# Gate columns of one chunk computed inside the triangular inverse and the recurrence, with another order of work around the first softmax

## The edit

Gate chunk 1 now fills levels 1 to 3 faster (two slices of the contraction, `ks`, in a level instead of one), and gate chunk 2 follows it: its slices 0 to 3 in levels 3 to 5, slices 4 to 7 behind the second and third step of the recurrence. The gate chunks behind the recurrence each move up one place. The banks of the gates are assigned by a table, and the projection's banks with them. VectorE splits GATE[3] at the end of the inverse; it goes from the scores straight to the choice of keys, with `out_low` between its rounds, and splits GATE[6] before the masked logits of tile 0, GATE[7] behind the maxima of tile 0 and PROJ[0][0] behind those of tile 1. ScalarE copies the outputs of gate 2 and gate 6 and takes their sigmoids later, the last three gates' behind the exponentials. The matmuls are the same in number and shape.

```diff
--- before.py
+++ after.py
@@ -415,7 +415,8 @@
             return list(range(8))[by_keys(j)[1]]
 
 
-        PROJ_BANK = (((6, 2), (4, 0)), ((0, 2), (4, 6)))
+        GATE_BANK = (7, 6, 7, 7, 6, 7, 6)
+        PROJ_BANK = (((4, 2), (6, 0)), ((0, 2), (4, 6)))
         RO_ORDER = (0, 2, 3, 4, 5, 1)
         PLEP_BANK = (6, 7, 0, 1)
 
@@ -689,8 +690,8 @@
             def gate_out(G, c, dst, ev):
 
                 act.wait_ge(w_used, G[c] + 1)
-                act.activation(dst[:, 2 * c:2 * c + 2, :], split3(bank(6 + c % 2), 2),
-                               ACT.Copy).then_inc(ev, 1)
+                b = GATE_BANK[c] if G is GATE else 6 + c % 2
+                act.activation(dst[:, 2 * c:2 * c + 2, :], split3(bank(b), 2), ACT.Copy).then_inc(ev, 1)
                 if c < 7:
                     ahead(G[c + 1])
 
@@ -701,7 +702,7 @@
 
                 act.wait_ge(w_used, GATE[c] + 1)
                 for k in range(2):
-                    m = act.activation(gate[:, 2 * c + k, :], split3(bank(6 + c % 2), 2)[:, k, :], ACT.Sigmoid,
+                    m = act.activation(gate[:, 2 * c + k, :], split3(bank(GATE_BANK[c]), 2)[:, k, :], ACT.Sigmoid,
                                        bias=gate_bias(2 * c + k))
                 m.then_inc(s_gate_ev, 1)
 
@@ -780,12 +781,14 @@
                     act.wait_ge(s_dinv, 2 * (n - 1) + t + 1)
                     act.activation(inv_t[:, t].rearrange("p a b -> p (a b)"), bank(4 + t),
                                    ACT.Copy).then_inc(s_inv, 1)
+                if n == 3:
+                    act.wait_ge(w_used, GATE[1] + 1)
+                    act.activation(gate[:, 2:4, :], split3(bank(6), 2), ACT.Copy).then_inc(s_gate_ev, 1)
+                if n == 4:
+                    ahead(GATE[2])
                 if n == 2:
                     act.activation(z_tok[:, :, Z_Z:Z_Z + 512], z_tok[:, :, Z_Z:Z_Z + 512],
                                    ACT.Silu).then_inc(s_zs, 1)
-            act.wait_ge(w_used, GATE[1] + 1)
-            act.activation(gate[:, 2:4, :], split3(bank(7), 2), ACT.Copy).then_inc(s_gate_ev, 1)
-
             def new_values_in(c):
 
                 t, rows_c = at_chunk(c)
@@ -803,11 +806,13 @@
                 act.wait_ge(s_wt_ps, c)
                 act.activation(w_t[:, c - 1].rearrange("p a b -> p (a b)"), bank(c)[:, 0:256], ACT.Copy,
                                scale=-1.0).then_inc(s_wt, 1)
-            ahead(GATE[2])
             for c in range(1, 4):
                 new_values_in(c)
                 delta_out_in(c - 1)
+            act.wait_ge(w_used, GATE[2] + 1)
+            act.activation(gate[:, 4:6, :], split3(bank(7), 2), ACT.Copy).then_inc(s_gate_ev, 1)
             delta_out_in(3)
+            ahead(GATE[3])
 
             def out_high(n, first_bank):
 
@@ -824,7 +829,6 @@
                                ACT.Copy).then_inc(s_ro, 1)
             act.wait_ge(s_ors, 1)
             act.activation(nrm[:, :, 0:8], nrm[:, :, 0:8], ACT.Sqrt).then_inc(s_orr, 1)
-            gate_out(GATE, 2, gate, s_gate_ev)
             for j in range(6):
                 act.wait_ge(s_rel_ps, j + 1)
                 t, hs = by_keys(j)
@@ -835,12 +839,12 @@
             act.wait_ge(s_gate_ev, 3)
             for c in range(6):
                 act.activation(gate[:, c, :], gate[:, c, :], ACT.Sigmoid, bias=gate_bias(c)).then_inc(s_gate, 1)
-            for c in range(4, 7):
+            for c in range(4, 6):
                 gate_sigmoid(c)
                 ahead(GATE[c + 1])
 
-            def exps(prb, src, scale, base):
-                for t in range(NT):
+            def exps(prb, src, scale, base, ts=range(NT)):
+                for t in ts:
                     act.wait_ge(s_nmx, base + t + 1)
                     for h in range(HEADS):
                         act.activation(prb[:, t, h, 0:P * (t + 1)], src(t, h), ACT.Exp,
@@ -859,8 +863,13 @@
                     act.activation(o_hi[:, 4 + 2 * b:6 + 2 * b, :], split3(bank(2 + b), 2),
                                    ACT.Copy).then_inc(s_pv_hi, 1)
 
+            exps(prob, lambda t, h: prob[:, t, h, 0:P * (t + 1)], HD ** -0.5, 0, (0,))
+            gate_out(GATE, 6, gate, s_gate_ev)
+            exps(prob, lambda t, h: prob[:, t, h, 0:P * (t + 1)], HD ** -0.5, 0, (1,))
+            act.wait_ge(s_gate_ev, 7)
+            for c in range(12, 14):
+                act.activation(gate[:, c, :], gate[:, c, :], ACT.Sigmoid, bias=gate_bias(c))
             last_gate_sigmoid()
-            exps(prob, lambda t, h: prob[:, t, h, 0:P * (t + 1)], HD ** -0.5, 0)
             ahead(PROJ[0][0])
             prob_tiles(prob_t, 0)
             act.dma_start(p_tok, p_2[0, 0].rearrange("(t p) d -> p t d", p=P)).then_inc(s_p, 16)
@@ -1309,9 +1318,11 @@
 
             def gate_chunk(G, c, ev, ks=None):
 
-                if c >= 2:
+                if G is GATE and c in (2, 3):
+                    pe.wait_ge(ev, (1, 3)[c - 2])
+                elif c >= 2:
                     pe.wait_ge(ev, c - 1)
-                b = split3(bank(6 + c % 2), 2)
+                b = split3(bank(GATE_BANK[c] if G is GATE else 6 + c % 2), 2)
                 weights_still(G[c], [b[:, 0, :], b[:, 1, :]], h_hi, h_lo, None, ks)
 
             def turn_y(js):
@@ -1447,13 +1458,15 @@
                 pe.wait_ge(s_inv0, t + 1)
                 start_of_inverse(t)
 
+            LEVEL_GATES = (((1, (3, 4)),), ((1, (5, 6)),), ((1, (7,)), (2, (0,))), ((2, (1, 2)),), ((2, (3,)),))
             for n in range(1, len(C_LEVELS)):
                 for t in range(NT):
                     pe.wait_ge(s_invd, 2 * (n - 1) + t + 1)
                     if n >= 2:
                         pe.wait_ge(s_prod, 2 * (n - 2) + t + 1)
                     product(t)
-                gate_chunk(GATE, 1, s_gate_ev, (n + 2,))
+                for c, ks in LEVEL_GATES[n - 1]:
+                    gate_chunk(GATE, c, s_gate_ev, ks)
                 if n == 1:
                     pe.wait_ge(s_at, 2)
                 for t in range(NT):
@@ -1519,7 +1532,7 @@
                                   v_new[rows_c, t, HD * h:HD * h + HD], start=(c == 0 and h == 0), stop=(h == HEADS - 1))
                 m.then_inc(s_o_ps, 1)
 
-            pe.wait_ge(s_gate_ev, 1)
+            pe.wait_ge(s_gate_ev, 2)
             solved_values(0, 1)
             for c in range(1, 4):
                 t, rows_c = at_chunk(c)
@@ -1541,6 +1554,8 @@
                 if c == 1:
                     solved_values(2, 3)
                 out_of_values(c)
+                if c < 3:
+                    gate_chunk(GATE, 2, s_gate_ev, range(2 * c + 2, 2 * c + 4))
 
             def turn_out(o, first_bank):
 
@@ -1569,7 +1584,7 @@
                             src = ik_dup[:, t].rearrange("p a b -> p (a b)")
                         m = pe.transpose(split3(bank(j), 2)[:, c, P * t:P * t + P], src, ident[:, :])
                 m.then_inc(s_ro_ps, 1)
-            gate_chunk(GATE, 2, s_gate_ev)
+            gate_chunk(GATE, 3, s_gate_ev)
             pe.wait_ge(s_ro, 6)
             def both_parities(left, right, sig, first_only=False):
 
@@ -1587,11 +1602,10 @@
                     yield j
 
             list(both_parities(lambda h: ro_t[:, 6 + h // 2, :], lambda h: ro_t[:, 10, :], s_rel_ps))
-            gate_chunk(GATE, 3, s_gate_ev)
+            gate_chunk(GATE, 4, s_gate_ev)
             pe.wait_ge(s_on, 1)
             pe.wait_ge(s_rel, 6)
             turn_out(o_tok, 0)
-            gate_chunk(GATE, 4, s_gate_ev)
             gate_chunk(GATE, 5, s_gate_ev)
             pe.wait_ge(s_o_ready, 2)
             list(both_parities(lambda h: ro_t[:, h // 2, :], lambda h: ro_t[:, 4 + h // 4, :], s_log_ps))
@@ -1607,10 +1621,8 @@
                     pe.matmul(o, hi[:, k, cols], h_lo[:, k, :], start=False, stop=False)
                     m = pe.matmul(o, lo[:, k, cols], h_hi[:, k, :], start=False, stop=(k == KD - 1))
                 m.then_inc((s_last_gate, w_used)[c], 1)
-            pe.wait_ge(s_last_gate, 2)
-            project(PROJ, 0, 0, 0, (2, 3), False)
-            pe.wait_ge(s_gate_ev, 8)
-            project(PROJ, 0, 0, 0, (0, 1), True)
+            pe.wait_ge(s_msk, 6)
+            project(PROJ, 0, 0, 0)
 
             def turn_probs(prb, base, js=range(6)):
                 for j in js:
@@ -1635,8 +1647,8 @@
                                               start=(s == 0), stop=(s == t))
                     m.then_inc(s_pv_ps, 1)
 
-            pe.wait_ge(s_msk, 6)
             turn_probs(prob, 0, range(2))
+            pe.wait_ge(s_gate_ev, 8)
             project(PROJ, 0, 1, 0, range(2))
             turn_probs(prob, 0, range(2, 6))
             project(PROJ, 0, 1, 0, (2,))
@@ -2240,6 +2252,8 @@
                     dve.wait_ge(s_tok_ev, N_TOK_BLK)
                 elif n < len(C_LEVELS) - 1:
                     rope((n - 2) // 2, n % 2)
+                else:
+                    ahead(GATE[1])
 
             dve.wait_ge(s_eg, 2)
             dve.wait_ge(s_zero, 1)
@@ -2311,14 +2325,13 @@
```

(12 more changed lines are left out.)

## What the kernel has to compute

```python
D_MODEL, SEQ, CHUNK = 1024, 256, 64          # one batch
def first_block(x, ...):
    h = rmsnorm(x, norm1_g[l])
    parts = split_cols(h @ w_in[l])           # q, k, v, z, beta, alpha, b_q, b_k, b_v, i_q, i_k, i_w, gate_a, gate_b
...
    o_a = gated_delta_rule(aq, ak, av, g, beta)                 # chunks of 64: triangular inverse, then a recurrence
    o_a = rmsnorm(o_a, a_norm_g[l]) * jax.nn.silu(parts["a_z"].reshape(b, s, A_HEADS, A_DV))
...
    o_b = dsa_attention(bq, bk, bv, iq, ik, iw)                 # relu scores, the 64 best keys of a query, softmax over them
    gate_a = jax.nn.sigmoid(parts["gate_a"] + b_gate[l][:D_MODEL])
    gate_b = jax.nn.sigmoid(parts["gate_b"] + b_gate[l][D_MODEL:])
    merged = gate_a * (o_a @ w_proj_a[l]) + gate_b * (o_b @ w_proj_b[l])
    x = x + merged @ w_out[l]
    x = x + hier_moe(rmsnorm(x, norm2_g[l]), ...)               # 16 experts, 2 per token
    return rmsnorm(x, final_norm_g)

def reference(x, ...):
    return second_block(first_block(x, ...), ...)               # the second block is untouched by the change
```

## Where the time went without the edit

| | |
|---|---|
| time, median of 3 runs | 877.19 us (876.97 to 877.27) |
| the profiled execution | 877.5 us, span 875.8 us |
| granted TensorE clock | 0.999 of full speed |
| PE busy | 859.4 us (98%) |
| VectorE (DVE) busy | 616.4 us (70%) |
| ScalarE (ACT) busy | 489.9 us (56%) |
| chain that ended last | PE 91%, DVE 5%, ACT 2%, DMA 1%, issue 1% |

### One profiled run, no edit

How to read it: one execution, slowest core, us unless ns; L and a number is a source line. 1 busy time by engine, 2 the same in 40 slices (tenths; PEclk the granted TensorE clock), 3 DMA queues, 4 the chain that set the end, 5 groups by cost and what they waited for, 6 DMA issues and landing times.

```text
span 875.8 us, 16638 instructions
## 1 busy us (share of the span) xinstructions
PE 859.4 (98%) x7250; PEld 793.5 (91%) x7250; DVE 616.4 (70%) x754; ACT 489.9 (56%) x594; POOL 43.1 (5%) x84
## 2 busy tenths in 40 slices
PE   8999989998999999999999999999999999999997
PEld 8998979998889899999989878999989999999976
DVE  6889666888858855478888897886565655555455
ACT  5567645747437753377767654767555443443344
POOL 8400000000000000000000000131000000000000
PEclk9999999999999999999999999999999999999999
DMA  8846210424209974579975444363266655555511
GB/s 249 297 165 215 97 52 3 145 97 157 97 1 334 382 284 160 188 261 369 358 271 206 161 152 145 97 221 116 99 196 219 209 192 193 192 187 179 203 57 49
DMA packets 89449, 158.85 MB, mean 181 GB/s; under 512 B 7464, under 2 KB 61216, under 8 KB 85408
## 3 DMA queue, kind: packets, MB, share of 16 engines
q1 hardware_dynamic: 88144, 154.90, 51.2%
q10 hardware_dynamic: 1232, 2.88, 0.9%
HBM read 155.67 MB, written 2.10 MB: 180 GB/s over the span
## 4 chain that ended last, share of the span: by engine, by line
PE 91%; DVE 5%; ACT 2%; DMA 1%; issue 1%; DVEq 0%
PE ps L1125 11%; PE ps L1130 10%; PE ps L1126 10%; PE ps L1192 8%; PE ps L1198 8%; PE ps L1193 8%; PE ps L1690 4%; PE ps L1686 4%; PE ps L1685 4%; PE ps L1779 2%; PE ps L1781 2%; PE ps L1780 2%; DVE w_lo L1997 1%; PE ps L1422 1%; PE ps L1879 1%
## 5 line engine op out<-in xcount | busy, mean ns | idle before, releaser
L1997 DVE TENSOR_TENSOR w_lo<-raw,w_hi 128x2048 fp32r<-128x2048 f32 (+2 forms) x148 | 333.5, 2259 | 133.4 <-ACT w_hi L583 132.2
L583 ACT ACTIVATE w_hi<-raw 128x2048 fp32r<-128x2048 f32 (+2 forms) x148 | 277.4, 1880 | 86.1 <-PE ps L1198 30.7
L1125 PE MATMUL ps<-h_hi,w_hi 128*128 128x256 f32 x688 | 169.2, 286 | 0.0
L1126 PE MATMUL ps<-h_lo,w_hi 128*128 128x256 f32 x688 | 167.1, 283 | 0.0
L1125 PEld LDWEIGHTS ps<-h_hi,w_hi 128*128 128x128 f32 x688 | 131.7, 191 | 1.6 <-issue 0.9
L1126 PEld LDWEIGHTS ps<-h_lo,w_hi 128*128 128x128 f32 x688 | 131.8, 192 | 0.4
L1192 PE MATMUL ps<-w_hi,h_hi 128*128 128x512 f32 (+1 forms) x240 | 94.5, 394 | 0.1
L1193 PE MATMUL ps<-w_hi,h_lo 128*128 128x512 f32 (+1 forms) x240 | 92.6, 386 | 0.0
L1130 PE MATMUL ps<-h_hi,w_lo 128*128 128x256 f32 x688 | 91.0, 283 | 0.0
L1130 PEld LDWEIGHTS ps<-h_hi,w_lo 128*128 128x128 f32 x688 | 86.3, 192 | 0.0
L1685 PE MATMUL ps<-w_hi,arena_rounded 128*128 128x256 f32 x320 | 78.7, 285 | 0.2
(11 more groups left out here) (496 smaller groups left out, 1380.8 us busy)
## 6 DMA issues: line engine op xcount, KB each, us to landing
raw<-in_w_in SPq DMA_DIRECT2D x35, 1024.0 KB, 5.0
raw<-in_w_exp_up SPq DMA_DIRECT2D x16, 1024.0 KB, 4.9
raw<-in_w_exp_down SPq DMA_DIRECT2D x16, 1024.0 KB, 4.9
raw<-in_w_exp_gate SPq DMA_DIRECT2D x15, 1024.0 KB, 5.6
raw<-in_w_ffn_gate SPq DMA_DIRECT2D x11, 1024.0 KB, 5.1
raw<-in_w_ffn_up SPq DMA_DIRECT2D x11, 1024.0 KB, 5.2
raw<-in_w_ffn_down SPq DMA_DIRECT2D x11, 1024.0 KB, 4.9
raw<-in_w_out SPq DMA_DIRECT2D x8, 1024.0 KB, 5.0
```

Source lines behind the costliest of these rows:

```text
L583: act.activation(w_hi[:, j % SPL, 0:kt * n], raw[:, j % RAW, 0:kt * n], ACT.Copy).then_inc(w_high, 1)
L1125: pe.matmul(o, hi[:, k, cols[c]], a_hi[:, k, :], start=begins(c, k), stop=False)
L1126: pe.matmul(o, hi[:, k, cols[c]], a_lo[:, k, :], start=False, stop=False)
L1997: dve.tensor_tensor(w_lo[:, j % SPL, 0:kt * n], raw[:, j % RAW, 0:kt * n], w_hi[:, j % SPL, 0:kt * n].bitcast(F32), sub).then_inc(w_ready, 1)
```

## Measured

The kernel needs nearly the same time, 0.27% more.

The changed kernel takes 879.73 us (median of 11 executions, 878.45 to 881.41), the kernel before 877.26 us in the same comparison (876.95 to 878.27): ratio 1.0027, 95% interval 1.0019 to 1.0036. The forecast was 875.8 us and a range of 873.0 to 878.3.

The account below looks back on a forecast made before the run. It took TensorE to bound the kernel, so only filled idle time could save: -1.7 (levels) - 2.7 (wait for probabilities) + 3.0 (new wait for GATE[7]) = -1.4 us, giving 875.8 us, range 873.0 to 878.3.

Parts of the forecast that it names:

- The levels absorb 1.7 us: In the inverse's levels, four more slices (2.9 us) meet 3.7 us of issue gaps; only about 1.7 us absorbed.
- The recurrence absorbs nothing: In the recurrence, another 2.9 us of slices fills no idle time: state ready at 146.04 us, PE's next step at 146.10.
- VectorE begins the choice of keys 8 us earlier: Around the softmax, the choice starts right behind the scores, some 8 us earlier, not after a split ending at 181.4.
- GATE[7] is split 27 us after the relevance matmuls begin: Behind the relevance matmuls, PE finishes gate 6 after about 24 us, GATE[7] is split after 27: 3 us new idle time.
- An idle microsecond costs a microsecond: Implied in the sum over TensorE's waits: idle time filled, vanished or new counts one for one, with no clock term.
- The way to the other side: 879.2 us: GATE[3]'s load lengthens the recurrence's issue gaps and GATE[7]'s wait reaches 5 us: 879.2 us; slower by over 0.2% had 0.20.
- vanished wait for probabilities: Around the softmax, PE's 2.7 us wait for the normalised probabilities disappears, counted as -2.7 us.

## Review

### Why the prediction was wrong

**The main cause.** The change took 5.8 us of TensorE's filler work (gate chunk 2) from behind the recurrence while VectorE's chain there became the limit: recurrence, head norms, scores, choice of keys, split of GATE[6], first masked logits and maxima, split of GATE[7]. The moved work also made that chain start later, by 3.5 us. So TensorE stood at gate 6 and gate 7 without their low weights for 2.9 and 1.5 us, and behind the longer wait its clock was low. Undoing only the move of the matmuls, with the new order kept, gave 874.5 us against 877.6 of the kernel before (ratio 0.9967, 0.9955 to 0.9979), with no such wait and a clock of 0.999 or more. VectorE took as long there from the start of the relevance matmuls to the end of GATE[7]'s split, 29.8 us against 30.0; the difference is that TensorE had 5.8 us more to do meanwhile. Undoing only the new order gave 1.0012 (1.0003 to 1.0022); both together are 1.0027 (1.0019 to 1.0036). If the parts added up, both together would be 0.9967 + 0.0012 = 0.9979; the 0.48% that is missing, 4.2 us (by the intervals some 2.6 to 5.8), is an estimate of what they cost each other. VectorE's early split of GATE[3] stood in both partial kernels, and what it does alone was not measured.

**The steps, one by one.**

- *The levels absorb 1.7 us.* Right in kind, a little small: slices worth 5.8 us delayed the transposes behind the recurrence by 3.5 us (152.66 to 156.15), so 2.3 us were filled: 1.8 us of issue gaps, which shrank from 3.7 to 1.9 us, and a wait of 0.5 us for the first state, which the sum did not have. In the traces of the five other kernels with the same slices 0.6 to 2.9 us were filled, so the agreement is no closer than that.
- *The recurrence absorbs nothing, as its state is ready just when TensorE takes the next step.* Right, though a step that starts 0.06 us behind its state could also end a wait; what tells is that 16 matmuls of the step before keep TensorE busy from 145.07 to 146.1. From the first state step to those transposes TensorE took 10.9 us before (141.73 to 152.66) and 14.0 us after (142.15 to 156.15), 3.1 us more for 2.9 us of slices.
- *VectorE begins the choice of keys 8 us earlier.* It was 6.5 us, 175.1 against 181.6.
- *GATE[7] is split 27 us after the relevance matmuls begin, which leaves 3 us of idle time.* This is the step that failed. It took 30.0 us (164.45 to 194.47), where TensorE at full clock would have been there after 24.4, so the term that was put at 3 us came to 5.8 us: waits of 4.5 us and 1.3 us in which the matmuls between them ran slowly. Two things were missing on VectorE's side. Between the two splits I named only the mask of 1.3 us, but the maxima of tile 0 stand there too, another 1.3 us (190.85 to 192.19). And I let the scores follow directly on the relevance matmuls, and did not follow VectorE's chain back over the head norms. There it waited 3.6 us, until 163.2, for a square root that ScalarE did behind the split of GATE[5] (1.9 us), six evictions (2.8 us) and a table load (1.3 us). With that split put behind the root the chain measured 28.1 us, and the kernel came to 1.0006 (0.9997 to 1.0016) in place of 1.0027 (1.0019 to 1.0036). The Trainium skill, "ScalarE: Activation LUTs", section "What ACT_TABLE_LOAD costs", gives about 1283 ns for such a load and a drain of about 1380 ns with it. The trace agrees on the load, 1.28 us, and shows no drain: the evictions end 0.02 us before the load and the root begins 0.01 us behind it.
- *An idle microsecond costs a microsecond.* This was implied, as the sum had no term for the clock. Behind the 2.9 us wait the granted clock was 0.57 on the mean of 3.4 us, and the 16 matmuls of gate 6's low half took 3.40 us instead of 2.08. In this execution that cost nothing on top, as gate 7 could not begin before its split ended at 194.47. It costs time where the low clock outlasts the waits: in the kernel with ScalarE's split behind the root, TensorE waited 2.8 us ahead of gate 7, and from gate 7's start to the projection's end it took 14.2 us instead of 11.6. In the eleven executions of the changed kernel the times were 878.45 to 879.86 us at a granted clock of 0.996 to 0.998 and 880.87 to 881.41 us at 0.993 and 0.994. With matmuls of no use put into the two waits the clock stayed at 0.999 or more, and the ratio was 1.0014 (1.0005 to 1.0023) in place of 1.0027; the intervals overlap and these executions still spread over 2.1 us, so a cost of 1.1 us by the clock is likely and not shown. The Trainium skill, "TensorE: Matmul & The Clock Gate", section "The HAM clock gate (the "warmup" mystery)", says that recent activity of the array sets its clock, with only two levels. The trace agrees, with 0.50 through 4.8 us behind two waits of 1.0 and 2.8 us in the kernel with the later split, and 1.00 in every stretch read without such a wait before it.
- *The way to the other side: 879.2 us.* This way had a wait for GATE[7] of 5 us and longer issue gaps in the recurrence, and a slowdown of over 0.2% had a chance of 0.20. The time was nearly that, by one half of the story, and that it came so near is in part luck. The wait for low weights was the cost (4.5 us in all); the other half, a load that collides with the small matmuls of the recurrence, is not in the trace, which lists no wait in the recurrence.

**The sum, by the trace.** Filled idle time -2.3 (forecast -1.7), vanished wait for probabilities -2.7 (forecast -2.7), new waits with the slow matmuls between them +5.8 (forecast +3.0): +0.8 us in place of -1.4. The last probabilities' transposes began 0.9 us later (209.09 to 209.95) and the span grew by 1.1 us. The rest of the measured 2.5 us, some 1.4 us, is not in this trace, and its cause stays open. The four executions at a clock of 0.993 or 0.994 carry a part of it. But two at 0.998 and the one at 0.996 also took 879.62 to 879.86 us, and the issue gaps of the levels differ by 1.9 us between traces of kernels with the same slices. The records of the other executions hold only clock and span, so how the rest divides between the two is not shown.

### What to carry to other kernels

Filler work of the engine that is always busy isn't free to move: where it stands it also covers the chain of another engine. Before moving it, follow that other chain back to its real start, over every wait on a third engine, and ask what will cover it afterwards. A change in two parts should be tried part by part: here one part alone gained 0.33%, the other alone lost 0.12%, and together they lost 0.27%. When a new wait of TensorE appears, look at the granted clock behind it (here it was low behind each wait of 2.5 us or more), ask whether the slowed matmuls lie on the path or only fill time ahead of the next wait, and expect executions to differ in it.

### What the runs showed of the hardware

- Waits of TensorE of 2.9 us, or of 1.0 and 2.8 us with 2.2 us of work between, were followed by a clock at its lower level, for most of 3.4 us in the changed kernel and for over 4.8 us in the one with ScalarE's split behind the root. Two waits of 1.4 and 1.3 us in the kernel before, at 204 to 209 us, left it at 1.00.
- The gaps of "issue" among the 64x64 matmuls of the inverse differ between executions and kernels that have the same instructions there: with the moved slices they came to 1.6, 1.9, 2.4, 2.8, 2.8 and 3.5 us, and the transposes behind the recurrence began between 155.55 and 157.78 us. One profile can't place a change of 1 us in this stage. The kernels without the moved slices had 3.7 and 3.9 us.
